# Value projections of the gated MLP inside attention, rows of x kept in DRAM meanwhile, and norms in twelve turns beside the projections

### Which function is being tuned?

```python
def rms_norm(x, g):
    y = xf * lax.rsqrt(jnp.mean(xf * xf, axis=-1, keepdims=True) + EPS)
    return (y * g.astype(jnp.float32)).astype(x.dtype)

def chunk_spatial_gate(u, v, ws, bs):       # chunks of 128, 8 heads of 128
    ...
    s = jnp.einsum('hij,bcjhd->bcihd', wm, vp) + jnp.swapaxes(bs, 0, 1)[None, None, :, :, None]
    ...
    return u * s

def block(...):
    mod = jax.nn.silu(c) @ w_ada + b_ada
    sh1, sc1, gt1, sh2, sc2, gt2 = [m[:, None, :] for m in jnp.split(mod, 6, axis=-1)]
    h = rms_norm(x, g1) * (1 + sc1) + sh1
    z = h @ w_in
    q, k, v, gu, gv = jnp.split(z, [...])
    ...
    attn = swa_prompt(q, k, v, sinks)
    ...
    u = jax.nn.gelu(gu)
    gvn = rms_norm(jax.nn.gelu(gv), gm_gain)
    gm = chunk_spatial_gate(u, gvn, gm_ws, gm_bs)
    mix = jnp.concatenate([attn.astype(x.dtype), gm], axis=-1) @ w_out
    x = x + gt1 * mix
    h2 = rms_norm(x, g2) * (1 + sc2) + sh2
    f, conv_state = conv_ffn(h2, conv_prev, w_gate, w_up, conv_w, conv_b, w_down)
    x = x + gt2 * f
```

### What does the change do?

The `gv` matmuls leave their stage and go into the turns of attention, one block of 128 tokens a turn, ahead of the transposes of the probabilities; their gelu and their sums of squares go into the same turns. The buffers for that need room: rows 3 to 15 of `xT` are given up in that time. In the first layer they are read again from the input, in the second they are written to DRAM after the channel MLP (`x_keep`), and in both they come back in two transfers before and during `oa`, which now follows `u`. Two slab buffers lie in that room, too. The norms go in twelve turns of four chunks of one tile beside `og` and beside the last `down` products: squares and mean of a turn follow directly on its adds, and the products of the tile before lie between. The channel MLP begins with two column blocks on tiles 0 and 1 only. The last two groups of `down` (9 and 10) are added up in PSUM. In the prologue x is read in rows instead of columns, and the first norm is applied in pairs of chunks as the modulation slabs arrive.

```diff
+    x_keep = nc.dram_tensor("x_keep", [128, NCH - AWAY, XW], F32, kind="Internal").ap()
+    ring += [place_away("away%d" % i, 8192 * i, [128, 4096], BF16) for i in range(FAR)]
...
+    def norm_act_square(nm, n, c4, ready):
+        a, b = TILES[nm][n]
+        for name, key in ready:
+            act.wait_ge(*at(name, key))
+        old = prior(nm, n, 2 - c4)
+        if old:
+            act.wait_ge(*at("nrm_mm", old))
+        act.activation(out=sq[c4 % 2][:, :, 0:b - a], in_=x_cols(nm, n, c4), func=AF.Square).then_inc(
+            *up("nrm_sq", (nm, n, c4)))
...
+    def beside_pe(nm, k):
+        if k:
+            norm_pe_mean(nm, (k - 1) // 4, (k - 1) % 4)
+
+    def beside_act(nm, k, ready, step):
+        n, j = divmod(k, 4)
+        if k < 12:
+            norm_act_square(nm, n, j, ready)
+        if n and j == 0:
+            norm_act_root(nm, n - 1)
+        if n == 3:
+            for c4 in range(4):
+                step(2, c4)
+        elif n and j:
+            for c4 in ((0,), (1, 2), (3,))[j - 1]:
+                step(n - 1, c4)
...
     def prologue():
...
+            for c4 in range(4):
+                sp.dma_start(out=xT[:, 4 * c4:4 * c4 + 4, :], in_=x_d[:, 4 * c4:4 * c4 + 4, :]).then_inc(
+                    *up("x_in%d" % c4, None, 16))
...
-            dve_gain(0, 0)
             for n in range(nt):
-                norm_dve_apply(nm, n, [])
+                norm_dve_root(nm, n)
+            for k in range(8):
+                for j in FIRST[max(2 * k, FREE):2 * k + 2]:
+                    dve_ada(0, j)
+                dve_pair(k)
...
     def attention(l):
...
+        def pe_gv(ps, n):
+
+            b = M["groups"][n]
+            R = SG if b == "s" else 128
+            q = nxt()
+            at_bank["gv", ps, n] = q
+            pe.wait_ge(*at(*busy[q]))
+            g0 = hc(PC) if b == "s" else hc(128 * b)
+            for half in range(2):
+                s = SLAB["gv", l, ps, half]
+                if n == 0:
+                    pe_slab(s)
+                v = slab(s, 8)
+                for c in range(8):
+                    ins = pe.matmul(bank[q][0:R, :], hT[:, 8 * half + c, g0:g0 + R], v[:, c, :],
+                                    start=(half == 0 and c == 0), stop=(half == 1 and c == 7))
+                if n == NG - 1:
+                    done(s, "gv_mm", (l, ps, n))
+            ins.then_inc(*up("gv_mm", (l, ps, n)))
+            busy[q] = ("gv_gelu", (l, ps, n))
...
                 for t in range(nq + 4):
-                    if t < nq:
+                    if early <= t < nq:
                         pe_q(p, t)
...
                         pe_values(p, t - 4)
+                    if 0 <= t - 3 < NG:
+                        pe_gv(p, t - 3)
                     if 0 <= t - 3 < nq:
                         pe_ptr(p, t - 3)
...
                         act_o(p, t - 4)
+                    if 0 <= t - 3 < NG:
+                        act_gelu(p, t - 3)
                     if 0 <= t - 3 < nq:
                         act_pT(p, t - 3)
...
                         dve_ada(0, ada[8 * p + t - 1][2])
+                    if 0 <= t - 3 < NG:
+                        dve_gv(p, t - 3)
...
     def gated_mlp(l, nm2, actA, nq, M):
...
+            for t in range(8 + AHEAD):
+                if t < 8:
+                    pe_u(t)
...
+                if t >= AHEAD:
+                    pe_spatial(t - AHEAD)
...
+            pe_out(l, "oa", lambda k, a, z: actA[:, k, a:z], order_a, tiles, beside_a)
             pe.wait_ge(*at("sg_gate", (l, 7, 2)))
...
+            around[0], turn[0] = 7, turn[0] % 7
+            pe_out(l, "og", lambda k, a, z: A[k][:, a:z], order_g, tiles, lambda n: beside_pe(nm2, n))
+            beside_pe(nm2, 12)
+            around[0] = 8
...
+            for m, end, done_by in ((AWAY, rows, None), (rows, NCH, ("sg_mm", (l, 7, 2)))):
+                if done_by:
+                    sp.wait_ge(*at(*done_by))
+                src = x_keep[:, m - AWAY:end - AWAY, xc(o0):XW] if l else x_d[:, m:end, :]
+                sp.dma_start(out=xT[:, m:end, xc(o0):XW] if l else xT[:, m:end, :], in_=src).then_inc(
+                    *up("x_back%d" % (m > AWAY), l, 16))
...
     def channel_mlp(l, nm2, nm_next):
...
+        turns = [[(0, 0), (0, 1)], [(1, 0), (1, 1)], [(0, 2)], [(1, 2)]] + [[(fc, ti) for ti in range(3)]
+                                                                           for fc in range(2, NFF)]
...
+        def pe_last(m, ti):
...
+            for g in (9, 10):
...
+                for k in range(4):
+                    ins = pe.matmul(bank[b][:, 0:z - a], v[:, k, (m % 8) * 128:(m % 8 + 1) * 128],
+                                    gT[g % 2][:, k, fw(a):fw(z)], start=(g == 9 and k == 0), stop=(g == 10 and k == 3))
...
-            for ti in range(3):
-                for m in range(16):
-                    pe_down(10, m, ti)
-                if ti:
-                    norm_pe(nm_next, ti - 1)
-            norm_pe(nm_next, 2)
+            around[0], turn[0] = 7, turn[0] % 7
+            for k in range(12):
+                for m in range(4 * (k % 4), 4 * (k % 4) + 4):
+                    pe_last(m, k // 4)
+                beside_pe(nm_next, k)
+            beside_pe(nm_next, 12)
+            around[0] = 8
...
+                for ti, (a, z) in enumerate(tiles):
+                    a = max(a, LAYER[1]["o0"])
+                    sp.wait_ge(*at("x_s2", (l, "dn", 10, 3)) if ti == 2 else at("down_add", (l, 10, 15, ti)))
+                    sp.dma_start(out=x_keep[:, :, xc(a):xc(z)], in_=xT[:, AWAY:NCH, xc(a):xc(z)]).then_inc(
+                        *up("x_kept", ti, 16))
```

More of the change, by code:

```diff
@@ L301, in norm_act_stats, with norm_pe_mean @@
             act.wait_ge(*at(name, key))
[L302 to L309, removed]
-        a, b = TILES[nm][n]
[L311 to L320, removed]
+        old = prior(nm, n, 2 - c4)
[3 more added lines that the diff above has]
+            *up("nrm_sq", (nm, n, c4)))
+    def norm_pe_mean(nm, n, c4):
+        a, b = TILES[nm][n]
+        if c4 == 0:
+            at_bank["nrm", nm, n] = 7
+            pe.wait_ge(*at(*busy[7]))
+        pe.wait_ge(*at("nrm_sq", (nm, n, c4)))
+        for j in range(4):
+            ins = pe.matmul(bank[7][:, 0:b - a], mean, sq[c4 % 2][:, j, 0:b - a], start=(c4 == 0 and j == 0),
+                            stop=(c4 == 3 and j == 3))
+        ins.then_inc(*up("nrm_mm", (nm, n, c4)))
+        busy[7] = ("nrm_sqrt", (nm, n))
     def norm_act_root(nm, n):
@@ L339, in norm_dve_apply @@
         p = w - SG if last else w
[L340 to L346, removed]
+        if c4 == 0:
+            dve.wait_ge(*at("nrm_rs", (nm, n)))
+            dve.wait_ge(*at(*h_free))
+        old = prior(nm, n, 2 - c4)
+        if old:
+            dve.wait_ge(*at("h_act", old))
+            if TILES[old[0]][old[1]][1] == PC + SG:
@@ L352, in norm_dve_apply @@
+        if last:
             dve.wait_ge(*at("nrm_t", (nm, n, c4)))
-            if n == 0 and c4 == 0:
-                dve.wait_ge(*at("gain5", (l, pi)))
             ch = 4 * c4 + 3
[L356 to L364, removed]
@@ new lines, in beside_pe, with beside_dve @@
+    def beside_pe(nm, k):
[13 more added lines that the diff above has]
+                step(n - 1, c4)
+    def beside_dve(nm, k, step):
+        n, j = divmod(k, 4)
+        if n == 3:
+            norm_dve_root(nm, 2)
+            for c4 in range(4):
+                step(2, c4)
+        elif n and j:
+            if j == 1:
+                norm_dve_root(nm, n - 1)
+            for c4 in ((0,), (1, 2), (3,))[j - 1]:
+                step(n - 1, c4)
+        elif n == 2 and nm[1] == 1:
+            norm_dve_flag(nm)
@@ new lines, in act_square, with pe_mean @@
+        def act_square(i):
+            c4, n = turns[i]
+            a, b = TILES[nm][n]
+            if n == 0:
+                act.wait_ge(*at("x_in%d" % c4))
+            if i >= 2:
+                act.wait_ge(*at("nrm_mm", (nm, turns[i - 2][1], turns[i - 2][0])))
+            act.activation(out=sq[i % 2][:, :, 0:b - a], in_=x_cols(nm, n, c4), func=AF.Square).then_inc(
+                *up("nrm_sq", (nm, n, c4)))
+        def pe_mean(i):
+            c4, n = turns[i]
+            a, b = TILES[nm][n]
+            q = 4 + n
+            pe.wait_ge(*at("nrm_sq", (nm, n, c4)))
+            for j in range(4):
+                ins = pe.matmul(bank[q][:, 0:b - a], mean, sq[i % 2][:, j, 0:b - a], start=(c4 == 0 and j == 0),
+                                stop=(c4 == 3 and j == 3))
+            ins.then_inc(*up("nrm_mm", (nm, n, c4)))
+            at_bank["nrm", nm, n] = q
+            busy[q] = ("nrm_sqrt", (nm, n))
@@ new lines, in act_pair @@
+        def act_pair(k):
+            ch = 2 * k
+            act.wait_ge(*at("gain2", k))
+            for n in range(nt):
+                a, b = TILES[nm][n]
+                p = b - a - SG if b == PC + SG else b - a
+                i = nt * k + n
```

(118 more changed lines are left out.)

577 lines of the change are left out of this document (267 added, 310 removed).

### What does the profiler show before the change?

The page is one execution under the profiler, slowest core; times in us unless marked ns, Lnnn a source line. Parts: engine busy times, 40 slices in busy tenths (PEclk is TensorE's granted clock), DMA queues, the critical chain, the costliest instruction groups (busy, mean ns, idle before and its releaser), DMA issues.

```text
span 3628.6 us, 60111 instructions; the slowest of 8 cores (3610.6 to 3628.6 us)
## 1 busy us (share of the span) xinstructions
PE 3202.1 (88%) x22372; PEld 1933.6 (53%) x22372; DVE 1817.2 (50%) x4175; ACT 813.2 (22%) x1847; POOL 148.9 (4%) x285
## 2 busy tenths in 40 slices
PE   0388889995999999999997678899789999999995
PEld 0144444553666666666664334455456666666663
DVE  0355553226455555555555564532545555555556
ACT  0434320104111111111112353211331111111114
POOL 0000000000000000000000000000000000000000
PEclk9676879988999999999999778799899999999997
DMA  9944537843856556666654101133333433443422
GB/s 188 179 69 65 84 59 112 144 77 62 140 103 119 106 103 118 117 114 110 115 101 76 28 13 29 36 70 72 66 71 72 81 71 70 76 88 71 80 51 94
DMA packets 58699, 317.11 MB, mean 87 GB/s; under 512 B 5384, under 2 KB 22056, under 8 KB 23600
## 3 DMA queue, kind: packets, MB, share of 16 engines
q0 software_dynamic: 40208, 286.64, 44.4%
q1 hardware_dynamic: 18208, 26.61, 2.5%
HBM read 589.36 MB, written 12.57 MB: 166 GB/s over the span
## 4 chain that ended last, share of the span: by engine, by line
PE 79%; DVE 9%; issue 3%; another core or an unknown queue 3%; ACT 3%; DMA 2%; DVEq 0%; ACTq 0%; POOL 0%; POOLq 0%; SPq 0%
PE P L1435 18%; PE P L1422 18%; PE P L1402 18%; PE P L1059 6%; PE P L1193 4%; PE P L1151 3%; DVE tn L349 2%; PE P L527 2%; PE P L253 2%; DVE st L924 2%; PE P L559 2%; DMA ring<-w_all 1%; DVE Pr L949 1%; PE P L614 1%
## 5 line engine op out<-in xcount | busy, mean ns | idle before, releaser
L1027 DVE SCALAR_TENSOR_TENSOR xT<-P,modT,xT 128x343 f32<-128x343 f32 (+5 forms) x1248 | 740.6, 595 | 591.5 <-PE P L1402 427.5
L1422 PE MATMUL P<-hT,ring 128*128 128x345 bf16 (+3 forms) x3072 | 510.1, 320 | 20.9 <-ACT hT L385 20.9
L1435 PE MATMUL P<-hT,ring 128*128 128x343 bf16 (+3 forms) x3072 | 503.3, 318 | 0.0
L1402 PE MATMUL P<-gT,ring 128*128 128x343 bf16 (+4 forms) x2688 | 474.6, 322 | 26.1 <-DVE sacc L1031 16.3
L1466 ACT ACTIVATE c<-P,table_s 128x343 f32<-128x343 f32 (+4 forms) x264 | 172.4, 654 | 1227.7 <-PE P L1422 1227.7
L1422 PEld LDWEIGHTS P<-hT,ring 128*128 128x128 bf16 x3072 | 299.5, 98 | 195.9 <-issue 23.7
L1435 PEld LDWEIGHTS P<-hT,ring 128*128 128x128 bf16 x3072 | 299.8, 98 | 174.7
L1402 PEld LDWEIGHTS P<-gT,ring 128*128 128x128 bf16 x2688 | 263.7, 98 | 189.6 <-issue 32.5
L1519 DVE TENSOR_TENSOR gT<-c,P 128x343 bf16<-128x343 f32 (+4 forms) x264 | 141.2, 535 | 386.5 <-PE P L1435 354.2
L1402 PE MATMUL P<-gT,far 128*128 128x343 bf16 (+4 forms) x1536 | 265.9, 315 | 0.0
L232 POOL DMA_DIRECT2D ring<-w_all x216 | 114.3, 531 | 2796.0 <-PE P L1435 828.1
(11 more groups left out here) (180 smaller groups left out, 3019.4 us busy)
## 6 DMA issues: line engine op xcount, KB each, us to landing
ring<-w_all POOLq DMA_DIRECT2D x216, 1024.0 KB, 10.5
far<-w_all POOLq DMA_DIRECT2D x56, 1024.0 KB, 12.6
xT<-x SPq DMA_DIRECT2D x2, 3096.0 KB, 81.9
y<-xT SPq DMA_DIRECT2D x8, 686.0 KB, 4.2
xT<-x SPq DMA_DIRECT2D x1, 3088.0 KB, 65.9
y<-xT SPq DMA_DIRECT2D x4, 684.0 KB, 3.9
x<-x SPq DMA_DIRECT2D x1, 1024.0 KB, 64.8
wraw<-wsT SPq DMA_DIRECT2D x2, 512.0 KB, 4.5
```

Source lines behind the costliest of these rows:

```text
L1027: ins = dve.scalar_tensor_tensor(out=xT[:, m, xc(a):xc(a) + p], in0=bank[b][:, 0:p], scalar=modT[:, l, gate + m, 0:1], in1=xT[:, m, xc(a): ...
L1402: ins = pe.matmul(bank[b][:, 0:z - a], v[:, k, (m % 8) * 128:(m % 8 + 1) * 128], gT[g % 2][:, k, fw(a):fw(z)], start=(k == 0), stop=(k == 3))
L1422: ins = pe.matmul(bank[b][:, 0:z - a + 2], v[:, k, :], hT[:, k, hc(a) - 2:hc(z)], start=(k == 0), stop=(k == NCH - 1))
L1435: ins = pe.matmul(bank[b][:, 0:z - a], v[:, 16 + k, :], hT[:, k, hc(a):hc(z)], start=(k == 0), stop=(k == NCH - 1))
```

### What were the times without the change?

| what | value |
|---|---|
| time, median of 3 runs | 3623.92 us (3621.12 to 3625.75) |
| the profiled execution's own time | 3629.68 us |
| its span, slowest core (of 8: 3610.6 to 3628.6) | 3628.6 us |
| TensorE busy / VectorE / ScalarE | 3202.1 / 1817.2 / 813.2 us |
| chain that ended last | PE 79%, DVE 9%, issue 3%, another core or an unknown queue 3%, ACT 3%, DMA 2% |
| TensorE's wait for squares (line 306) | 150.4 us in 33 waits |
| TensorE's wait for normalised probabilities (line 949) | 72.9 us in 54 waits |
| channel MLP, first layer, 898 to 1942 us | TensorE busy 1044.00 us, granted clock 1.00 |
| channel MLP, second layer, 2651 to 3547 us | TensorE busy 895.53 us, granted clock 1.00 |
| one tile's gate product there, 16 matmuls | 2.65 us |
| before the first norm's end, 0 to 151 us | DMA engines busy 0.96, 192 GB/s |

### Faster or slower?

Change in run time: -6.2%.

The changed kernel takes 3404.40 us (median of 3 runs, 3389.23 to 3404.72) against 3623.92 us: a ratio of 0.9381, 95% interval [0.9341, 0.9422]. The profiled execution took 3389.23 us, its span is 3388.0 us, and the spans of the eight cores lie between 3382.5 and 3388.0. In the two longer runs two cores of one die show a lower granted clock (0.942 to 0.945, against 0.949 to 0.953) and spans of 3398 to 3404 us, while the other six stay at 3375 to 3391; stages are therefore compared by the profiled executions, whose spans differ by 240.6 us where the medians differ by 219.5.

What follows compares the result with a forecast made beforehand. TensorE sets the time, busy 3202 of 3629 us; the change acts where it is not dense. 108 (attention) + 131 (norms) + 22 (work ahead) + 23 (prologue) - 10 (x) = 274, so 3350 us, 8 in 10 between 3260 and 3430.

Steps and rivals of the forecast that it cites:

- 108 us from attention: Both layers' attention: gv in the gaps gives 351 and 311 us instead of 414 and 356; the least certain term.
- 153 from the norms and the work ahead of them: Norms at four stage ends in turns, 131 us, plus fewer adds and steadier work ahead of these tails, 22 us.
- 23 from the prologue: Prologue before the first layer: its 38 us shrink by about 23.
- 10 for returning rows of x: Cost of x's rows read back, 7.7 MB a layer, 57 us of transfer mostly under u; charged 10 us.
- 131 us at four ends: 36 us off the norm after the channel MLP, 36 off each of two behind og, 23 off the last.
- 22 from denser work ahead of them: Ahead of the four norm tails: fewer adds and steadier work save 22 us.
- The strongest case against: Attention: softmax delayed 4 us in some 42 turns (168), gv hides nothing, x's returns exposed (114): 3730 us; slower 0.03.

### Why was the prediction right?

It said 3350 us, 3260 to 3430, and faster; the kernel took 3404.40 us. Its sum was 108 us from attention, 153 from the norms and the work ahead of them, 23 from the prologue, less 10 for returning rows of x: 274 in all. The spans of the two profiled executions differ by 240.6 us, the medians by 219.5.

The main cause is that two kinds of idle or slow time of TensorE are gone: attention with gv became 125 us shorter, and the four stretches that hold a norm 134 us. Against this stand 48 us more in the first layer's oa.

**The main cause, first half: gv fills attention.** The prediction took attention and gv as so much work at full clock, in denser turns at a clock near 0.85. Measured, the clock of the attention stretches went from 0.75 and 0.77 to 0.91 and 0.93, and attention with gv from 435.1 to 358.1 and from 367.9 to 319.5 us: 125 us less, where 108 were forecast. With gv alone put behind the turns, everything else as changed, the kernel took 0.965 of the time before instead of 0.938: about 97 us are lost, the mask matmul of attention went from 390 ns back to 516, and the wait for normalised probabilities came back (74.8 us). So gv paid twice: its matmuls lie in waits, and the attention matmuls around them run faster.

That the size came out near the forecast is in part luck. The clock rose further than the 0.85 that was taken, and the idle time fell less: 35 and 44 us of the two attention stretches are left idle, where some 15 each were taken. And some 8 of the 125 us, an estimate, are not the change's: in the profile before, two cores, the measured one among them, ran about 100 us of the first layer's attention at a granted clock of 0.81 that the others don't show, and needed 431 and 435 us for attention with gv; the six others needed 424 to 429.

**The main cause, second half: norms in turns.** Forecast were 131 us at four ends and 22 from denser work ahead of them. The four stretches that hold a norm lost 26.1, 49.0, 26.4 and 32.3 us, 134 in all. With a tile's squares, means and products in one block again, the kernel took 0.961 of the time before: about 84 us are lost (100 of the 134 by the spans of these stretches), and TensorE waited 77.5 us for squares at the four ends instead of 18.2, as long as in the kernel before (74.4). The stretches of og were then as long as before; what survives, some 38 us, lies in the two channel MLP stretches. About 21 us of that are the two waits for the last tile's normed values (10.63 and 10.29 us), which are gone even with whole-tile norms; the channel MLP now begins with two column blocks on the first two tiles, so other work covers them. The rest was not isolated; the sums of the last two groups of `down`, now kept in PSUM, may be in it.

**The prologue.** Forecast 23 us, measured 18.5: the first key matmul starts at 150.6 instead of 169.1 us. The norm no longer follows the last modulation slab as a block; the slabs themselves still set the time. The DMA engines are busy without a gap until then, and TensorE waits some 5 us for each slab:

```profile
0.00:151.00 151.00, 34.13 (x578) 21.58 (x579) 52.34 (x111) 44.88 (x55) 11.56 (x25) 0.76 1.00 203
```
```profile
138.04 1.00 PE L274 MATMUL P<-scT,ring 128*128 128x5 bf16 x32 [5.16 <-DMA ring<-w_all]
144.16 0.99 PE L274 MATMUL P<-scT,ring 128*128 128x5 bf16 x32 [5.12 <-DMA ring<-w_all]
150.63 6.24 PE L689 MATMUL P<-ring,hT 128*128 128x256 bf16 x32 [5.48 <-DMA ring<-w_all]
```

**The step that failed: the cost.** The prediction charged 10 us, for the rows of x that come back, and nothing else. The cost was 48 us in the first layer's oa (66.0 to 114.0), and the rows of x were not its cause: with the transfer that falls into oa left out, oa took 115.6 us. What was overlooked is that gv's stage had also carried modulation slabs. The change puts 12 of them into oa, three behind each of its own four slabs. TensorE waited 34 us for slabs in this oa, 10 us went to the 12 products themselves, and 5 to oa's matmuls at a lower clock. With 8 of the 12 slabs moved into attention, oa took 68 us and the kernel 0.923 of the time before. Two limits met there. Four buffers hold one oa slab and three modulation slabs, so the next oa slab was issued only when a group ended; with the products spread out, oa took 94.8 us. And then the DMA engines were full, at 170 GB/s. A slab is 1 MB as it lands, so 16 of them, oa's four included, take an estimated 99 us at that rate (16 x 1.05 / 170), in a stage with 66 us of matmuls.

With 48 in place of 10, the prediction's own sum would have been 236 us, and 240.6 is what the spans show. That this fits so well is luck: attention gave 17 us more than forecast, the norms with the work ahead of them 19 less, the prologue 4 less, and 11 us came in u, the spatial product and the second layer's oa, for which the sum had no term.

**The strongest case against** was that gelu and sums of squares delay the softmax chain by 4 us in each turn. They do cost something: ScalarE now loads a function table twice a turn, 38 loads before gelu and 34 before the exponentials, 1.283 us each, or 92 us of its time in all, where the kernel before had 2 before the exponentials and 2 before the gelu of gv. What shows on TensorE is a wait of 28.7 us for banks that the exponentials have still to read, and not in each turn: eight of its ten waits, 3.4 to 3.6 us each, lie two by two at the ends of the four passes. How much of it the loads cause was not measured by itself.

### What carries over to other kernels?

A stage of dense matmuls is worth most inside a stage of short, dependent ones: it fills their waits, and it raises the clock at which they run, so count both stages at full clock and ask at what clock the mixture will run. A norm behind a projection leaves the path when its squares follow the adds chunk by chunk and the next stage starts on the tiles that are ready. When a stage is dissolved, list everything that lay in it, background loads above all: they land in another stage, and that stage is then at least as long as the larger of its matmuls and its bytes.

### What did the runs show of the hardware?

The clock of a stretch is not a fixed property of its instructions. Between 200 and 365 us the same matmuls of attention ran at a granted clock of 0.92 to 0.94 on all cores in the changed kernel's profile, and at 0.78 to 0.80 on six cores in that of the kernel with oa's modulation products spread out, whose TensorE instructions are identical up to the end of the spatial product. Full speed is 2.4 GHz and the lower level 1.2 GHz, but the second figure is not a mixture of these two. Within that stretch the clock stands at 1.00 in the first profile and at 0.81 in the second, and the mask matmul takes 435 ns there at nearly every one of its 36 executions, against 390 at 1.00 and 609 at 0.50:

```profile
210.00:290.00 80.00, 80.00 (x675) 41.51 (x672) 60.42 (x190) 60.24 (x165) 4.22 (x8) 1.00 0.59 97
```
```profile
210.00:280.00 70.00, 69.55 (x507) 34.14 (x512) 45.23 (x141) 44.46 (x119) 2.64 (x5) 0.81 0.42 77
L776 PE MATMUL P<-tableb_s x36: 434/435/609, 208.5 to 323.6; 128*128 128x512 bf16 x36
```

The two other cores show the same 0.81 later, from 515 to 543 us for one, and lost as much there. What brought the 0.81 isn't known. It cost some 15 us of 3388 on each core, so differences below 0.5% between kernels with such a stretch say little.

From 640 to 719 us of the kernel with oa's modulation products spread out, with nothing but weight slabs on their way and the DMA engines busy without a gap (1.01), 170 GB/s landed. A weight slab is cast from float32 to bf16 on its way, so 170 GB/s landed are 340 GB/s read. The Trainium skill, "DMA: Bandwidth & Descriptors", section "Where 436 GB/s comes from", puts the HBM side of a core at about 358 GB/s; the trace comes close to that, with all eight cores loading at once.

A switch between exponential and gelu costs ScalarE 1.283 us, in order of time from the changed kernel:

```profile
228.79 1.28 ACT L987 ACT_TABLE_LOAD   x1 [1.09 <-PE P L852]
230.08 0.60 ACT L987 ACTIVATE Gall<-P 128x512 bf16<-128x512 f32 x1
```

The Trainium skill, "ScalarE: Activation LUTs", section "What ACT_TABLE_LOAD costs", has 1283 ns for the load and 1380 ns more for a drain. The trace agrees on the first; a further 1.38 us between the load and the gelu does not appear here, where ScalarE had been idle before the load. Nor does it at the load before the norm's root, which stands between a square and the root with 0.02 us idle before it and 0.01 behind.
